# Hybrid layer on one core: slot order of the expert loads, the last down matrices, signals of the sum banks, and queries written reversed

## What was changed

- Loads of the gate and up matrices of one expert are issued in the order in which their slots come free, not gate first.
- In both layers the last loads were gate 14, up 14, down 13, gate 15, up 15, down 14, down 15; they become gate 14, up 14, gate 15, up 15, down 13, down 14, down 15. TensorE, VectorE and ScalarE take the gate and up step of expert 15 ahead of the down step of expert 13.
- The last scatter signals each of the four sum banks as it is done; before, all four were signalled after the look at the flag.
- Queries are written reversed within each block of 128, the bias is loaded straight into its place, and the attention weights are turned back by the transpose that was there already. The four matmuls that turned the bias go, and their copies out.
- The residual of the attention's output is added in four matmuls behind the attention loop, in place of twelve instructions that only kept TensorE busy (`stay_warm(6, 4)`); before, it was written first, at steps 12 and 13 of the loop.

```diff
             for e in range(0, NE, 2):
                 used += [(layer, "g", 0), (layer, "u", 0)] if e == 0 else []
-                used += [(layer, "g", e + 1), (layer, "u", e + 1), (layer, "d", e)]
+                used += [(layer, "g", e + 1), (layer, "u", e + 1)] if e + 2 < NE else []
+                used += [(layer, "d", e)]
                 used += [(layer, "g", e + 2), (layer, "u", e + 2)] if e + 2 < NE else []
+                used += [(layer, "g", e + 3), (layer, "u", e + 3)] if e + 4 == NE else []
...
-                    expert_load(layer, "g", e)
-                    expert_load(layer, "u", e)
+                    for part in sorted("gu", key=lambda part: freed.get(previous[layer, part, e], -1)):
+                        expert_load(layer, part, e)
...
-                for e in range(FIXED + 1, NE):
+                for e in range(FIXED + 1, NE - 2):
                     both(e)
                     expert_load(layer, "d", e - 1)
-                expert_load(layer, "d", NE - 1)
+                both(NE - 2)
+                both(NE - 1)
+                for e in range(NE - 3, NE):
+                    expert_load(layer, "d", e)
...
                     for i in range(4):
                         tt, c = i // 2, i % 2
-                        last = pe.matmul(Y[i][:, :], hTG[:, 1, 256 + tt * P:256 + (tt + 1) * P], ys[:, c * 512:(c + 1) * 512],
-                                         start=False, stop=True, skip_group_check=True)
-                    last.then_inc(s["scattered"], 1)
+                        ins = pe.matmul(Y[i][:, :], hTG[:, 1, 256 + tt * P:256 + (tt + 1) * P], ys[:, c * 512:(c + 1) * 512],
+                                        start=False, stop=True, skip_group_check=True)
+                        if last:
+                            filled(ins, f"y{layer}", i)
+                    if not last:
+                        ins.then_inc(s["scattered"], 1)
...
                     turn_lite(1)
+                    pe.wait_ge(s["ht_ready"], NE - 2)
+                    gate_up_lite(3)
                     down_lite(1)
-                    gate_up_lite(3)
                     turn_lite(2)
...
-                    pe.wait_ge(s["o_done"], NE * (PASSES - 1) + 1)
-                for i in range(4):
-                    pe.sem_inc(full[where[f"y{layer}", i][0]], 1)
...
-            pe.wait_ge(ld_bias, 16)
-            for i in range(4):
-                before_fill(pe, "bias", i)
-                filled(pe.matmul(ps("bias", i)[:, :], reverse, braw[:, 2 * i:2 * i + 2, :], start=True, stop=True), "bias", i)
...
-                    last = pe.transpose(ps("atT", i)[:, kt * P:(kt + 1) * P], at[:, i % 2, kt * P:(kt + 1) * P], ident)
+                    last = pe.transpose(ps("atT", i)[:, kt * P:(kt + 1) * P], at[:, i % 2, kt * P:(kt + 1) * P], reverse)
...
-                elif k == 12:
-                    pe.wait_ge(Sm["x_ready"], 8)
-                    residual("yb", (0, 1))
                 elif k == 13:
-                    residual("yb", (2, 3))
...
-            before_fill(pe, "oTb", 2)
-            stay_warm(6, 4)
+            pe.wait_ge(Sm["x_ready"], 8)
+            for i in range(4):
+                tt, n = i // 2, i % 2
+                pe.matmul(ps("yb", i)[:, :], alphaI, xN[:, tt, n * 512:(n + 1) * 512], start=False, stop=False)
...
-                go(qz[0:DH, h, 0, :], ps(name, i)[0:DH, 0:T], ACT.Copy, scale=DH ** -0.5)
-                emptied(go(qz[DH:P, h, 1, :], ps(name, i)[DH:P, 0:T], ACT.Copy, scale=DH ** -0.5), name, i)
+                for half in range(2):
+                    a = half * DH
+                    last = go(qz[a:a + DH, h, half, :].rearrange("p (b c) -> p b c", c=P)[:, :, ::-1],
+                              ps(name, i)[a:a + DH, 0:T].rearrange("p (b c) -> p b c", c=P), ACT.Copy, scale=DH ** -0.5)
+                emptied(last, name, i)
```

More of the change, by code:

```diff
@@ L190, in build @@
         bias = view(8192, HB, T)
-        braw = view(13312, HB, T)
         sc = view(10240, 2, 2 * T)
@@ L308, in build @@
         fill("v", 2, (6, 7))
-        fill("bias", 4, (4, 5, 6, 7))
         ITEMS = 2 * HB
@@ L379, in build @@
         moe_sems = [{n: sem(f"moe{layer}_{n}") for n in """first_gate P_built G_built gathered xe_ready gu_done sg_ready h_ready ht_done
-            ht_ready down_done ys_ready scattered o_ranks o_P o_gathered o_xe o_loaded o_gu o_sg o_h o_ht o_htr o_down o_ys
+            ht_ready down_done ys_ready lite_left lite_right scattered o_ranks o_P o_gathered o_xe o_loaded o_gu o_sg o_h o_ht o_htr o_down o_ys
             o_done""".split()} for layer in range(DEPTH)]
@@ L420, in settle_experts @@
                     settle((layer, part, e), s)
-                if e > FIXED:
+                if FIXED < e < NE - 2:
                     settle((layer, "d", e - 1), home[next(later)][0])
-            settle((layer, "d", NE - 1), home[next(later)][0])
+            for e in range(NE - 3, NE):
+                settle((layer, "d", e), home[next(later)][0])
             return used
@@ L427, in build @@
             settle(n, 3 + n % RING)
-        used = settle_experts(0, (home[4][0], home[5][0]), (home[6][0], home[7][0]), home[8][0], home[9][0])
-        left = sorted(range(3, POOL), key=lambda s: used.index(held[s]))
+        used = [settle_experts(0, (home[4][0], home[5][0]), (home[6][0], home[7][0]), home[8][0], home[9][0])]
+        left = sorted(range(3, POOL), key=lambda s: used[0].index(held[s]))
         for j in range(8):
@@ L432, in build @@
         at_b = [home[BASE_B + j][0] for j in range(8)]
-        settle_experts(1, (at_b[2], at_b[3]), (at_b[4], at_b[5]), at_b[6], at_b[7])
+        used.append(settle_experts(1, (at_b[2], at_b[3]), (at_b[4], at_b[5]), at_b[6], at_b[7]))
         def after_load(eng, key):
@@ L486, in _ @@
             which = {}
+            freed = {}
+            for layer in range(DEPTH):
+                freed.update({key: i for i, key in enumerate(used[layer])})
             def expert_load(layer, part, e):
@@ L946, in down, with scatter @@
                     last.then_inc(s["down_done"], 1)
-                def scatter(pair, ready=True):
+                def scatter(pair, ready=True, last=False):
                     if ready:
@@ L988, in down_lite @@
                     if j >= 2:
-                        pe.wait_ge(s["ys_ready"], 2 * (e - 1))
+                        pe.wait_ge(s["lite_left"], j - 1)
+                        pe.wait_ge(s["lite_right"], j - 1)
                     after_load(pe, (layer, "d", e))
@@ L1046, in experts @@
                 four_lite()
-                pe.wait_ge(s["ys_ready"], 2 * NE)
-                scatter(GROUPS - 1, ready=False)
-                pe.wait_ge(s["scattered"], GROUPS)
+                pe.wait_ge(s["lite_left"], 4)
+                pe.wait_ge(s["lite_right"], 4)
+                scatter(GROUPS - 1, ready=False, last=True)
             def overflow(layer):
@@ L1056, in overflow @@
                 with pe.If(more > CAP):
+                    for i in range(4):
+                        wait_full(pe, f"y{layer}", i)
                     pe.sem_inc(s["o_done"], 1)
@@ L1178, in half_out @@
                 after_load(pe, BASE_B + 6 + n)
+                if half == 0:
+                    before_fill(pe, "yb", i)
                 for j in (0, 1):
@@ L1182, in half_out @@
                     last = pe.matmul(ps("yb", i)[:, :], kT[:, kc, tt * P:(tt + 1) * P], slot(BASE_B + 6 + n)[:, kc, :],
-                                     start=False, stop=kc == KC - 1)
+                                     start=kc == 0, stop=kc == KC - 1)
                 if half:
@@ L1426, in result_lite @@
                                   ACT.Copy)
-                    last.then_inc(s["ys_ready"], 1)
+                    last.then_inc(s["lite_left"], 1)
                 def two_experts(pair, last=False):
@@ L1448, in experts @@
                 silu_lite(2)
+                silu_lite(3)
                 result_lite(1)
-                silu_lite(3)
                 result_lite(2)
@@ L1470, in experts @@
                             go(ys[0:CAP, 0:512], YD[0:CAP, :], ACT.Copy).then_inc(s["o_ys"], 1)
+                    act.wait_ge(s["o_done"], NE * (PASSES - 1) + 1)
             squares(0)
@@ L2020, in result_lite @@
                                                (YD, XG)[j % 2][32 * c:32 * c + 32, 0:256])
-                    last.then_inc(s["ys_ready"], 1)
+                    last.then_inc(s["lite_right"], 1)
                 def four_lite():
@@ L2035, in four_lite @@
                     hidden_lite(2)
+                    hidden_lite(3)
                     result_lite(1)
                     turned_lite(2)
-                    hidden_lite(3)
                     result_lite(2)
@@ L2104, in experts @@
                             dve.tensor_copy(ys[0:CAP, 512:1024], YD[CAP:P, :]).then_inc(s["o_ys"], 1)
+                    dve.wait_ge(s["o_done"], NE * (PASSES - 1) + 1)
             layer_norm(0, "ya", lnp)
@@ L2128, in _ @@
```

(3 more changed lines are left out.)

## The program it belongs to

```python
x = layer_norm(DN_ALPHA * x + h, ln_w[l, 0], ln_b[l, 0])     # h: the mixer of layer l
y = grouped_moe(x, router_w, router_b, moe_w_gate[l], moe_w_up[l], moe_w_down[l])
x = layer_norm(DN_ALPHA * x + y, ln_w[l, 1], ln_b[l, 1])

# attention, per block of 128 queries
rel = q_pos[:, None] - k_pos[None, :]
bias = dist_bias[:, jnp.clip(rel, 0, t_len - 1)]
s = jnp.einsum('bhiqd,bhikd->bhiqk', q_blk, k_sh) * scale + bias[None, :, None]
s = jnp.where(rel >= 0, s, -jnp.inf)
p = jax.nn.softmax(s, axis=-1)
attn = p[:, :, 0] - lam_val * p[:, :, 1]

# experts: gate is zero except for two experts of each token
for e in range(N_EXPERTS):
    h = jax.nn.silu(x @ w_gate[e]) * (x @ w_up[e])            # 1024 -> 512
    y = y + gate[..., e:e + 1] * (h @ w_down[e])              # 512 -> 1024
```

## Where the time went without the edit

| | before |
|---|---|
| median of 3 runs | 865.83 us (863.96 to 868.47) |
| profiled execution | 865.8 us, span 863.8 us |
| TensorE busy (PE) | 797.2 us, 92% |
| VectorE busy (DVE) | 272.7 us, 32% |
| ScalarE busy (ACT) | 180.1 us, 21% |
| main DMA queue, share of 16 engines | 75.1%, 241.18 MB |
| TensorE's waits for an up matrix at L968 | 25.5 us, 4 times |
| TensorE's wait for a down matrix at L994 | 1.2 us, once |
| chain that ended last | PE 81%, DVE 6%, DMA 5%, SyncE's queue 3% |

### One profiled run, no edit

How to read it: one execution, slowest core, us unless ns; L and a number is a source line. 1 busy time by engine, 2 the same in 40 slices (tenths; PEclk the granted TensorE clock), 3 DMA queues, 4 the chain that set the end, 5 groups by cost and what they waited for, 6 DMA issues and landing times.

```text
span 863.8 us, 11178 instructions
## 1 busy us (share of the span) xinstructions
PE 797.2 (92%) x4504; PEld 467.7 (54%) x4504; DVE 272.7 (32%) x789; ACT 180.1 (21%) x449; POOL 54.4 (6%) x47
## 2 busy tenths in 40 slices
PE   6999999999999999999479999999999999999762
PEld 5887568845644434444238768555753444344331
DVE  1565855634411111112113133442631111121104
ACT  2442241512111011101013124552210111011002
POOL 1020220101100000000004000000300000000001
PEclk9999999999899999999789999999899999999878
DMA  9955332277589999999999630217998999999991
GB/s 312 385 204 179 99 114 98 99 291 269 183 327 370 392 396 393 393 396 393 392 395 374 236 113 6 93 49 262 399 395 318 395 393 392 397 392 392 395 390 55
DMA packets 108994, 248.91 MB, mean 288 GB/s; under 512 B 4936, under 2 KB 7568, under 8 KB 108944
## 3 DMA queue, kind: packets, MB, share of 16 engines
q1 hardware_dynamic: 103808, 241.18, 75.1%
q0 software_dynamic: 1456, 5.26, 1.8%
q10 hardware_dynamic: 3680, 1.77, 0.8%
HBM read 247.13 MB, written 1.06 MB: 287 GB/s over the span
## 4 chain that ended last, share of the span: by engine, by line
PE 81%; DVE 6%; DMA 5%; SPq 3%; issue 1%; ACT 1%; POOL 0%; ACTq 0%; POOLq 0%; PEldq 0%; DVEq 0%
PE bank L916 18%; PE bank L588 16%; PE bank L944 10%; PE bank L895 6%; PE bank L954 5%; SPq L494 3%; PE bank L1182 3%; PE bank L838 3%; DMA arena<-in_moe_w_up 3%; DMA arena<-in_moe_w_down 2%; PE bank L561 2%; PE bank L910 2%; PE bank L1170 2%; PE bank L597 2%; PE bank L968 2%; PE bank L820 1%
## 5 line engine op out<-in xcount | busy, mean ns | idle before, releaser
L1235 ACT ACTIVATE arena<-bank 128x512 f32<-128x512 f32 (+6 forms) x154 | 71.8, 471 | 511.6 <-PE bank L916 145.9
L916 PE MATMUL bank<-arena 128*64 128x512 f32 x704 | 155.3, 593 | 0.0
L588 PE MATMUL bank<-xT,arena 128*128 128x256 f32 x640 | 144.3, 384 | 1.2 <-DVE xT L1590 1.0
L588 PEld LDWEIGHTS bank<-xT,arena 128*128 128x128 f32 x640 | 121.4, 192 | 19.5 <-issue 3.2
L916 PEld LDWEIGHTS bank<-arena 128*64 128x64 f32 x704 | 49.7, 137 | 95.6 <-issue 95.3
L944 PE MATMUL bank<-arena 128*64 128x512 f32 x352 | 80.0, 596 | 0.0
L968 PE MATMUL bank<-arena 128*32 128x256 f32 x512 | 38.8, 470 | 25.5 <-DMA arena<-in_moe_w_up 25.5
L1993 DVE COPY arena<-bank 64x512 f32<-64x512 f32 x24 | 16.7, 694 | 134.4 <-PE bank L944 134.4
L895 PEld LDWEIGHTS bank<-arena,xN 128*128 128x128 f32 x448 | 53.8, 194 | 6.8 <-issue 4.8
L895 PE MATMUL bank<-arena,xN 128*128 128x128 f32 x448 | 55.1, 278 | 1.4 <-ACT arena L1235 1.4
L2210 POOL TENSOR_TENSOR xN<-xN,arena 128x512 f32<-128x512 f32 x14 | 20.1, 1452 | 556.3 <-DVE xN L1800 556.3
(11 more groups left out here) (228 smaller groups left out, 756.9 us busy)
## 6 DMA issues: line engine op xcount, KB each, us to landing
arena<-in_moe_w_gate SPq DMA_DIRECT2D x32, 2048.0 KB, 18.6
arena<-in_moe_w_up SPq DMA_DIRECT2D x32, 2048.0 KB, 21.1
arena<-in_moe_w_down SPq DMA_DIRECT2D x30, 2048.0 KB, 19.3
arena<-in_a_w_in SPq DMA_DIRECT2D x7, 2048.0 KB, 20.7
arena<-in_b_w_kv SPq DMA_DIRECT2D x4, 2048.0 KB, 22.1
arena<-in_a_w_out SPq DMA_DIRECT2D x2, 2048.0 KB, 7.9
arena<-in_b_w_q SPq DMA_DIRECT2D x2, 2048.0 KB, 22.4
arena<-in_b_w_out SPq DMA_DIRECT2D x2, 2048.0 KB, 8.1
```

The source lines that it names most:

```text
L588: last = pe.matmul(ps(name, i)[:, 0:T], slot(n)[:, kc, ct * P:(ct + 1) * P], xT[:, kc, :], start=kc == 0, stop=kc == KC - 1)
L916: last = pe.matmul(GU[par][64 * half:64 * half + 64, :], xeT[:, kc, par * CAP:(par + 1) * CAP], w[:, :, kc, 256 * half:256 * half + 256], ...
L1235: return act.activation(out_, in_, f, **kw)
```

## Measured

The edit saved 1.5% of the run time.

The changed kernel takes 852.98 us (median of 4 runs, 851.81 to 854.30), the kernel before 866.62 us (median of 4, 863.96 to 868.47): a ratio of 0.9848 (95% interval 0.9818 to 0.9878), 13.6 us less by the medians. Its profiled execution has a span of 849.8 us, 14.0 us under that of before.

The account below looks back on a forecast made before the run. The weight stream was taken to bound both expert stages and TensorE the attention. Gains of 7 + 4 + 3.3 + 0.5 less 1.5, about 13.3 us, gave 852.5 us, range 847.5 to 858.5.

Parts of the forecast that it names:

- The holes of the stream: Expert stages, both layers: expert 5's up matrix, loaded first, fills the dry moment; stream ends earlier, about 4 and 3 us.
- The bias matmuls: Attention, bound by TensorE: the matmuls that turned the bias go, 3.43 us; with the residual about 4 us.
- The residual: Attention: 1.72 us leave the chain, about 0.9 us of which come back behind the loop.
- The last norm: End of layer 1: with banks signalled one by one, statistics can end 0.7 us behind the scatter, 3.3 us gained.
- Layer 0's norm: Behind layer 0's last scatter: bank signals gain about 0.5 us, since warming instructions stand between there.
- The order of the last down matrices: End of both layers: last landing unmoved; three short steps each wait for a matrix, low clock loses 1.5 us in all.

## Looking back

### Why the prediction was right

The forecast was 852.5 us out of 865.8 us, 13.3 us less; 853.0 us was measured, 13.6 us less (ratio 0.9848, interval 0.9818 to 0.9878). The main cause is the weight stream, 6.6 us of the gain: each layer's stretch of experts is held at its end by the landing of its last matrices, and the stream no longer runs dry for a moment when a load waits for a slot while the one behind it could go. With the gate load put first again and all else changed, the kernel was 7.8 us slower by its ratio to the kernel before, and the two expert stages took 201.4 us each again, where they take 198.1 and 198.3 us. Next come the signals of the sum banks at the end of layer 1 (3.3 us) and the bias matmuls (3.4 us). Three smaller steps of the forecast missed, as the list says.

- **The holes of the stream, put at 7 us: right.** The forecast was that the up load of expert 5, sent ahead of a gate load whose slot is late, fills a gap in the stream, and that the end of the layer comes earlier by the gap. The expert stages got shorter by 3.5 us in layer 0 and 3.1 us in layer 1. The lead lasts to the last landing, though the stream now runs further ahead of TensorE: SyncE waits more often for a slot that the gate and up matmuls hold (19 times, 13 before), but the DMA share stays at 1.02 and above from 240 to 460 us.
- **The bias matmuls, 3.43 us: right.** From the first transposes after layer 0 to the end of the attention loop it took 130.4 us before, 126.9 us with only the queries reversed and the bias loaded straight, and 126.7 us after; all four kernels with the bias matmuls lie at 130.2 to 130.4 us, all four without them at 126.2 to 127.3 us. In the chain the bias matmuls stood between the value matmuls and the first scores with no wait on either side.
- **The residual, put at 0.8 us gained (1.72 us off the chain, 0.9 us back behind the loop): wrong.** The step that failed is that 1.72 us leave the chain. They mostly filled a wait. From the first scores to the second half of the output matmuls it took 84.97 us before, and the same within 0.01 us in the four other kernels that have the residual in its old place. With the residual behind the loop it took 85.47 us after the whole change, 86.09 us with the gate load first again and 84.93 us with the old order of the last matrices: nothing gained, and up to 1.1 us lost. Without the residual, TensorE stands still longer for VectorE and ScalarE near the end of the attention loop, 2.0 us at the first of two waits where it had been 0.3 us. In two of the three kernels it then ran at the low clock for a moment: the granted clock was 0.66 from 557 to 560 us after the whole change, 0.57 from 560 to 564 us with the gate load first, and 1.00 in the third, the fastest one. Behind the loop four matmuls of 3.44 us stand where 2.59 us of warming were, and that part got 0.6 us longer. The move was in no run by itself; these figures are from the kernels that have it among other parts.
- **The last norm, put at 3.3 us: right.** From the start of the last down step to the end it took 20.1 us before, 16.8 us after, and 16.8 us with only the signals of the sum banks changed.
- **Layer 0's norm, put at 0.5 us: mis-sized.** With only the signals of the sum banks changed it was 2.0 us, because a gap of 1.75 us ahead of the warming instructions went too. In the whole change this stretch got 1.0 us longer all the same, from 13.8 to 14.8 us: a gap of 1.36 us came back among them, and the last down step ahead of them took 3.39 us in place of 1.93 us.
- **The order of the last down matrices, put at 1.5 us lost to the low clock: the size fits, the mechanism does not.** The last landing did not move, as forecast. The last down step of layer 0 took 3.39 us in place of 1.93 us after a wait of 2.94 us, the granted clock of the window around it being 0.57, so mostly the lower of its two levels, 1.2 GHz. The Trainium skill describes this in "TensorE: Matmul & The Clock Gate", section "HAM oscillation — how this bites in real kernels": a tile whose matmuls are shorter than the wait for the next operand lets the engine fall back to the low clock, and the next tile starts in it. The trace agrees for that step and for the last but one down step of layer 1 (3.43 us after a wait of 3.35 us), but not for the last but one of layer 0, which took 1.93 us after a wait of 2.92 us. Yet in the whole change the slow step does not hang on the new order: with the old order put back it was slow too, 3.31 us. What the order costs there is the gap of 1.36 us among the warming instructions, 1.6 us in that stretch, and by the times nothing that can be told apart (a ratio of 0.9852 with the old order put back, 0.9848 for the whole change). Put by itself into the kernel before, the same part made it 7.4 us slower by the medians, 5.2 us of them between the last down step of layer 0 and the transposes: 3.0 us in the new gap and 1.6 us in the slow step. The prediction did not see that.

Summed over the stages behind the first, the change is worth 11.9 us; 2.1 us more of the profiled difference lie in a stretch before anything that was changed, and the medians have such luck of the clock in them as well. The same terms had been put at 13.3 us. The holes gave 0.4 us less, and the attention with its residual 0.9 us less. The norm of layer 0 gained 1.5 us more than forecast, and the slow step and the gap took that much more than forecast back: two misses that cancel. That the total came within half a microsecond is luck in these parts.

### What to carry to other kernels

Where a queue of loads is met in program order and a trace shows the DMA share falling while buffers are free, look for a load that waits in front of one that could go: putting the load whose buffer comes free first in front gave 6.6 us here, in two places. Before counting a piece of work on the critical chain as gain, look at what stood right behind it in the chain; here 1.72 us of matmuls mostly filled a wait for VectorE and ScalarE, and taking them out gained nothing. And try each part of a bundle on its own and left out: one part of this one, the order of the last loads, cost 7.4 us alone and at most 1.6 us in company.

### What the runs showed of the hardware

- The same code, up to the gate load of expert 4 in layer 0, took 238.1 to 242.9 us in eight profiled executions. The granted clock is one thing that differs: from the first logits of the routing to that load it took 37.4 us in the kernel before, where the granted clock from 215 to 225 us was 0.66, and 34.1 us in the changed kernel, where it was 0.92. The part ahead of those logits varied too, from 203.0 to 208.9 us. Whether TensorE meets the low clock in the short waits of the routing is a matter of the single execution, and it is as large as many a change.
- TensorE can stand still in a run of instructions that wait for nothing. Such a gap among the warming instructions behind layer 0 stood in all three kernels that have the new order of the last matrices: 3.01 us with that order alone, 1.36 us in the changed kernel, 1.47 us in the changed kernel with the gate load first. It stood in none of the five others. In the kernel with the longest gap one packet of instructions (0.02 MB) was under way within it, in a stream that kept the DMA engines at their full share, but such a packet also passed in kernels without a gap. What TensorE waits for there is not shown.
- A wait of one length does not always end in the low clock. Of the down steps of 32 matmuls at the end of a layer, one took 1.93 us after a wait of 2.92 us and the next one 3.39 us after 2.94 us, in the same execution.
- Writing the queries reversed within blocks of 128 cost ScalarE nothing that shows: it is busy 180.0 us after and 180.1 us before.
